# Front of an eight-core attention, pooling and linear-attention layer: order of transfers, x in pieces, and who rounds the w_v chunks

**Trace summary.** The page is one execution under the profiler, slowest core; times in us unless marked ns, Lnnn a source line. Parts: engine busy times, 40 slices in busy tenths (PEclk is TensorE's granted clock), DMA queues, the critical chain, the costliest instruction groups (busy, mean ns, idle before and its releaser), DMA issues.

```text
span 240.6 us, 3768 instructions; the slowest of 8 cores (234.5 to 240.6 us)
## 1 busy us (share of the span) xinstructions
PE 225.4 (94%) x1325; PEld 199.4 (83%) x1325; DVE 181.9 (76%) x331; ACT 123.2 (51%) x233; POOL 174.5 (73%) x161
## 2 busy tenths in 40 slices
PE   7699999999999999999899999953999999999994
PEld 6488888999689899999789989943788888999773
DVE  0499996249999999999999999999459895551122
ACT  2665583054566776536583749960525464522210
POOL 1589559879986996999997877899999998000020
PEclk9889999999999999999999999996559999999999
DMA  5999823853543354232334532661783996011002
GB/s 110 278 319 236 263 76 77 143 153 90 131 114 94 104 147 103 80 96 78 103 105 157 143 98 68 109 216 31 233 204 107 256 264 221 0 33 57 0 0 87
DMA packets 16899, 31.18 MB, mean 130 GB/s; under 512 B 2401, under 2 KB 9074, under 8 KB 16626
## 3 DMA queue, kind: packets, MB, share of 16 engines
q1 hardware_dynamic: 16882, 30.96, 46.8%
HBM read 30.43 MB, written 0.52 MB: 129 GB/s over the span
## 4 chain that ended last, share of the span: by engine, by line
DVE 48%; PE 43%; issue 4%; DMA 2%; ACT 1%; SPq 0%; DVEq 0%; ACTq 0%
DVE relus L1068 17%; PE ps L382 9%; PE ps L383 8%; PE ps L384 8%; PE ps L675 5%; PE ps L654 4%; DVE a_tok L1075 3%; DVE cand L1088 3%; DVE ksq L1029 3%; DVE scores L1058 2%; DVE xu_lo L1141 2%; PE ps L718 2%; PE ps L644 2%; PE ps L677 2%; DMA x_raw<-in_xT 2%
## 5 line engine op out<-in xcount | busy, mean ns | idle before, releaser
L1252 POOL TENSOR_TENSOR own_lo<-raw,own_hi 128x384 fp32r<-128x384 f32 (+2 forms) x40 | 52.8, 1335 | 11.7 <-ACT own_hi L795 11.3
L1068 DVE TENSOR_SCALAR_CACHE_REDUCE relus<-scores,cand 128x1024 uint8<-128x1024 f32 x32 | 40.6, 1269 | 0.0
L795 ACT ACTIVATE own_hi<-raw 128x384 fp32r<-128x384 f32 (+2 forms) x40 | 22.9, 579 | 14.0 <-PE ps L384 8.0
L675 PE MATMUL ps<-kd,xu_hi 128*128 128x384 f32 x56 | 21.2, 429 | 6.5 <-DVE xu_lo L1141 6.3
L382 PE MATMUL ps<-wa_hi,hT_hi 128*128 128x468 f32 x64 | 24.7, 385 | 1.9 <-DVE hT_lo L1012 1.9
L383 PE MATMUL ps<-wa_lo,hT_hi 128*128 128x468 f32 x64 | 24.8, 387 | 0.0
L384 PE MATMUL ps<-wa_hi,hT_lo 128*128 128x468 f32 x64 | 24.6, 384 | 0.0
L1141 DVE SCALAR_TENSOR_TENSOR xu_lo<-xu_raw,rstd,xu_hi 128x512 fp32r<-128x512 f32 x14 | 18.9, 1357 | 5.7 <-ACT xu_hi L846 5.7
L1012 DVE SCALAR_TENSOR_TENSOR hT_lo<-x_raw,norm_g,hT_hi 128x512 fp32r<-128x512 f32 x16 | 15.0, 936 | 8.3 <-ACT hT_hi L764 8.3
L1361 POOL TENSOR_TENSOR wo_lo<-wo_raw,wo_hi 128x1024 fp32r<-128x1024 f32 x8 | 20.4, 2545 | 0.7
L382 PE MATMUL ps<-wg_hi,hT_hi 128*128 128x288 f32 x64 | 19.3, 301 | 0.3 <-PE ps L384 0.2
(11 more groups left out here) (240 smaller groups left out, 675.1 us busy)
## 6 DMA issues: line engine op xcount, KB each, us to landing
x_raw<-in_xT SPq DMA_DIRECT2D x16, 256.0 KB, 5.5
raw<-in_w_own SPq DMA_DIRECT2D x16, 256.0 KB, 2.7
wo_raw<-in_w_out SPq DMA_DIRECT2D x8, 512.0 KB, 5.4
xu_raw<-in_x SPq DMA_DIRECT2D x14, 256.0 KB, 5.6
raw<-in_w_a SPq DMA_DIRECT2D x8, 234.0 KB, 4.8
raw<-in_w_own SPq DMA_DIRECT2D x8, 224.0 KB, 2.7
raw<-in_w_own SPq DMA_DIRECT2D x8, 192.0 KB, 2.5
raw<-in_w_gv SPq DMA_DIRECT2D x8, 192.0 KB, 2.5
```

The lines of the kernel that those rows point to most:

```text
L675: mm(bank[c][:, 0:2 * GKW], xu_hi[:, i % 2, tiles(c)], flat(kd[:, t, :, :]), start=first, stop=final, skip_group_check=True)
L795: run(own_hi[m % RING][:, 0:own_width(m)], raw[:, i % RAW, 0:own_width(m)], ACT.Copy).then_inc(own_rounded, 1)
L1068: link(vec.tensor_scalar(out=seen[:, 0:S], in0=scores[:, :], scalar1=threshold, scalar2=None, op0=op, op1=ALU.add, accum_out=cnt[:, :]))
L1252: gp.tensor_tensor(own_lo[m % RING][:, 0:width], raw[:, (NSHARED + m) % RAW, 0:width], own_hi[m % RING][:, 0:width].bitcast(F32), ALU.subt ...
```

**Old kernel.**

| | before |
|---|---|
| time, median of 3 runs | 243.75 us (243.36 to 244.51) |
| the profiled execution's own time | 242.32 us |
| its span on the slowest core (core 5) | 240.6 us |
| spans of the eight cores | 234.5 to 240.6 us |
| busy: TensorE matmul | 225.4 us, 94% |
| busy: VectorE | 181.9 us, 76% |
| busy: GpSimd | 174.5 us, 73% |
| busy: ScalarE | 123.2 us, 51% |
| chain of waits that ended last | VectorE 48%, TensorE 43%, issue 4%, DMA 2% |

**Computes.**

```python
def hybrid_layer(x, norm_g, w_in, ...):
    h = rms_norm(x, norm_g)
    proj = h @ w_in
    (aq, ak, av, az, iq, ik, iw, pu, pz, gq, gk, gv, gg, gz) = split_columns(proj)
    q = rms_norm(aq, att_q_gain) * (ATT_HEAD_DIM ** -0.5)
    k = rms_norm(ak, att_k_gain)
    # scores of the indexer: relu(iq . ik), summed over 4 heads with weights iw;
    # the 256 best keys of each query are attended to
    ya = sparse_attention(q, k, av, iq, ik, iw * IDX_HEADS ** -0.5) * silu(az)
    yb = pool_mixer(pu, pool_w, pool_scale) * silu(pz)
    glog = log_sigmoid(gg @ gla_w_gate + gla_b_gate) / GLA_TAU
    yc = rms_norm(gla_chunked(gq, gk, gv, glog), gla_out_gain) * silu(gz)
    return x + concatenate([ya, yb, yc]) @ w_out
```

**Modification.** The first chunk of x comes in four pieces of 256 columns, and norm_g's transfer is issued by ScalarE. w_a's first chunk is rounded by ScalarE and its rest is made by VectorE. Three w_g loads are issued ahead of w_iq, and the small constants go between the other five. ScalarE rounds the eight w_v chunks, before it waits for `rstd`; GpSimd takes their rests, six of them before the power for `rstd` and two behind it. The first own chunk is rounded ahead of the dots, the next two between them. Square sums of the first chunk come after the rounding of all its pieces.

```diff
--- before.py
+++ after.py
@@ -56,6 +56,9 @@
 OWN_FIRST = [2 * s if s < T else 2 * T + 3 * (s - T) for s in range(SLOTS + 1)]
 assert NOWN == OWN_FIRST[SLOTS]
 RAW, RING, XRAW = 3, 3, 4
+FIRST = 4
+PIECES = [(0, n * S // FIRST, (n + 1) * S // FIRST) for n in range(FIRST)]
+PIECES += [(k, 512 * half, 512 * half + 512) for k in range(1, K) for half in range(2)]
 NORMS_IN = {1: (0, 1), 2: (2, 3), 4: (4, 5), 6: (6, 7)}
 NORM_AT = (4, 5, 7, 8, 12, 13, 16, 17)
 
@@ -237,6 +240,9 @@
 
         first_in, const_in, band_in, wpd_in, scale_in = (sem(n) for n in ("first_in", "const_in", "band_in", "wpd_in", "scale_in"))
         xT_in = [sem(f"xT_in{i}") for i in range(8)]
+        first_x = [sem(f"first_x{n}") for n in range(FIRST)]
+        w0_rounded, w0_split = sem("w0_rounded"), sem("w0_split")
+        wv_rounded = sem("wv_rounded")
         w_in = [sem(f"w_in{i}") for i in range(RAW)]
         xu_in = [sem(f"xu_in{i}") for i in range(XRAW)]
         iq_in, gv_in, res_in, out_out = (sem(n) for n in ("iq_in", "gv_in", "res_in", "out_out"))
@@ -296,12 +302,18 @@
         def own_width(m):
             return OWN_W[m // K]
 
+        def pieces(i):
+
+            return FIRST // 2 * (i + 1) if i < 2 else FIRST + i - 1
+
         @block.sync
         def _(sp):
             def load_w(i):
 
-                if i >= RAW:
-                    sp.wait_ge(w_ready, i - RAW + 1)
+                if i == RAW:
+                    sp.wait_ge(w0_split, 1)
+                elif i > RAW:
+                    sp.wait_ge(w_ready, i - RAW)
                 if i < NSHARED:
                     b, k = i // K, i % K
                     src = d[("w_a", "w_g", "w_v")[b]][:, k, :]
@@ -321,22 +333,27 @@
                 t, half = STATE_TILES[i % (T - 1)], i // (T - 1)
                 sp.dma_start(xu_raw[:, i % XRAW, :], d["x"][tiles(t), XW * half:XW * (half + 1)]).then_inc(xu_in[i % XRAW], 16)
 
-            sp.dma_start(norm_g[:, :], d["norm_g"]).then_inc(first_in, 16)
-            for k in range(K):
+            beside = ([("const", const[:, :])], [("w_gate", wg[GP:GP + RANK, :]), ("b_gate", wg[GP + RANK:GP + RANK + 1, :])],
+                      [("valid", valid[:, :])], [("qgain", qgain[:, :]), ("kgain", kgain[:, :])], [("gain_o", gain_o[:, :])])
+            load_w(0)
+            for n, (_, first, end) in enumerate(PIECES[:FIRST]):
+                sp.dma_start(x_raw[:, first // 512, first % 512:first % 512 + end - first],
+                             d["xT"][0:P, first:end]).then_inc(first_x[n], 16)
+            for k in range(1, K):
                 load_w(k)
                 for half in range(2):
                     i = 2 * k + half
                     if i >= 8:
-                        sp.wait_ge(hT_ready, i - 7)
+                        sp.wait_ge(hT_ready, pieces(i - 8))
                         sp.wait_ge(x_squared, i - 7)
                     sp.dma_start(x_raw[:, i % 8, :], d["xT"][k * P:(k + 1) * P, 512 * half:512 * half + 512]).then_inc(xT_in[i % 8], 16)
+            for i in range(K, K + RAW):
+                load_w(i)
             sp.dma_start(w_iq[:, :, :], d["w_iq"]).then_inc(iq_in, 16)
-            for i in range(K, 2 * K):
+            for i in range(K + RAW, 2 * K):
                 load_w(i)
-            for name, dst in (("const", const[:, :]), ("qgain", qgain[:, :]), ("kgain", kgain[:, :]), ("gain_o", gain_o[:, :]),
-                              ("w_gate", wg[GP:GP + RANK, :]), ("b_gate", wg[GP + RANK:GP + RANK + 1, :]),
-                              ("valid", valid[:, :])):
-                sp.dma_start(dst, d[name]).then_inc(const_in, 16)
+                for name, dst in beside[i - K - RAW]:
+                    sp.dma_start(dst, d[name]).then_inc(const_in, 16)
             for i in range(2 * K, 3 * K):
                 load_w(i)
             load_own(0, 3)
@@ -391,10 +408,15 @@
 
 
             for k in range(K):
-                pe.wait_ge(w_ready, k + 1)
+                if k == 0:
+                    pe.wait_ge(w0_split, 1)
+                else:
+                    pe.wait_ge(w_ready, k)
                 for t in range(T):
-                    if t % 4 == 0:
-                        pe.wait_ge(hT_ready, 2 * k + t // 4 + 1)
+                    if k == 0 and t % 2 == 0:
+                        pe.wait_ge(hT_ready, t // 2 + 1)
+                    elif t % 4 == 0:
+                        pe.wait_ge(hT_ready, pieces(2 * k + t // 4))
                     last = three(bank[t][:, 0:WA], hT_hi[:, k, tiles(t)], hT_lo[:, k, tiles(t)], wa_hi[:, k, :], wa_lo[:, k, :],
                                  k == 0, k == K - 1)
                     if k == K - 1:
@@ -434,7 +456,7 @@
                 if k == 0 and b >= 2:
 
                     pe.wait_ge(own_kept, b - 1)
-                pe.wait_ge(w_ready, NSHARED + m + 1)
+                pe.wait_ge(w_ready, NSHARED + m)
                 hi, lo = own_hi[m % RING], own_lo[m % RING]
                 last = three(bank[2 + b % 2][:, 0:OWN_W[b]], hT_hi[:, k, tiles(OWN)], hT_lo[:, k, tiles(OWN)],
                              hi[:, 0:OWN_W[b]], lo[:, 0:OWN_W[b]], k == 0, k == K - 1)
@@ -454,7 +476,7 @@
                 if s >= 2 and first == 0:
                     pe.wait_ge(b_kept, s - 1)
                 w_hi, w_lo = ((wg_hi, wg_lo), (wv_hi, wv_lo))[s // T]
-                pe.wait_ge(w_ready, (2 + s // T) * K)
+                pe.wait_ge(w_ready, (2 + s // T) * K - 1)
                 for k in range(first, end):
                     last = three(bank[s % 2][:, 0:WB], hT_hi[:, k, tiles(t)], hT_lo[:, k, tiles(t)], w_hi[:, k, :], w_lo[:, k, :],
                                  k == 0, k == K - 1)
@@ -755,26 +777,45 @@
             run = nc.scalar.activation
 
 
+            act.dma_start(norm_g[:, :], d["norm_g"]).then_inc(first_in, 16)
             run(rsum[:, 0:1], nc.const_aps.tensor(0.0, [P, 1]), ACT.Copy)
 
+            act.wait_ge(w_in[0], 16)
+            run(wa_hi[:, 0, :], raw[:, 0, 0:WA], ACT.Copy).then_inc(w0_rounded, 1)
             act.wait_ge(first_in, 16)
+            for n, (_, first, end) in enumerate(PIECES[:FIRST]):
+                act.wait_ge(first_x[n], 16)
+                run(hT_hi[:, 0, first:end], flat(x_raw[:, 0:2, :])[:, first:end], ACT.Copy, scale=norm_g[:, 0:1]).then_inc(hi_ready, 1)
             for i in range(2 * K):
                 k, cols = i // 2, slice(512 * (i % 2), 512 * (i % 2) + 512)
-                act.wait_ge(xT_in[i % 8], 16 * (i // 8 + 1))
-                run(hT_hi[:, k, cols], x_raw[:, i % 8, :], ACT.Copy, scale=norm_g[:, k:k + 1]).then_inc(hi_ready, 1)
+                if k:
+                    act.wait_ge(xT_in[i % 8], 16 if i < 10 else 32)
+                    run(hT_hi[:, k, cols], x_raw[:, i % 8, :], ACT.Copy, scale=norm_g[:, k:k + 1]).then_inc(hi_ready, 1)
                 if i >= 4:
                     act.wait_ge(sq_added, i - 1)
                 run(sq_sum[:, cols] if k == 0 else x_sq[:, i % 2, :], x_raw[:, i % 8, :], ACT.Square).then_inc(x_squared, 1)
 
             act.wait_ge(iq_in, 16)
-            act.wait_ge(hT_ready, 2 * K)
+            act.wait_ge(hT_ready, len(PIECES))
             act.wait_ge(sq_added, 2 * K)
             run(flat(wiq_hi[:, :, :]), flat(w_iq[:, :, :]), ACT.Copy).then_inc(wiq_rounded, 1)
+            for i in range(2 * K, 3 * K):
+                act.wait_ge(w_in[i % RAW], 16 * (i // RAW + 1))
+                run(wv_hi[:, i % K, :], raw[:, i % RAW, 0:WB], ACT.Copy).then_inc(wv_rounded, 1)
+            def round_own(m):
+
+                if m >= RING:
+                    act.wait_ge(own_used, m - RING + 1)
+                else:
+                    act.wait_ge(wiq_split, 1)
+                i = NSHARED + m
+                act.wait_ge(w_in[i % RAW], 16 * (i // RAW + 1))
+                run(own_hi[m % RING][:, 0:own_width(m)], raw[:, i % RAW, 0:own_width(m)], ACT.Copy).then_inc(own_rounded, 1)
+
             act.wait_ge(rstd_ready, 1)
             for t in range(T):
                 act.wait_ge(a_made, t + 1)
                 run(a_tok[:, t, :], bank[t][:, 0:WA], ACT.Copy, scale=rstd[:, t:t + 1]).then_inc(a_kept, 1)
-
             r_own = rstd[:, OWN:OWN + 1]
             act.wait_ge(iq_made, 1)
             run(iq_tok[:, :], bank[0][:, 0:IH * IDIM], ACT.Copy, scale=r_own).then_inc(iq_kept, 1)
@@ -783,16 +824,7 @@
                 run(ik_hi[0:IDIM, 512 * half:512 * half + 512], bank[2 + half][0:IDIM, :], ACT.Copy).then_inc(ik_rounded, 1)
             act.wait_ge(iqT_made, 1)
             run(flat(iq_hi[0:IDIM, :, :]), bank[4][0:IDIM, :], ACT.Copy).then_inc(iq_rounded, 1)
-
-            def round_own(m):
-
-                if m >= RING:
-                    act.wait_ge(own_used, m - RING + 1)
-                else:
-                    act.wait_ge(iq_made, 1)
-                i = NSHARED + m
-                act.wait_ge(w_in[i % RAW], 16 * (i // RAW + 1))
-                run(own_hi[m % RING][:, 0:own_width(m)], raw[:, i % RAW, 0:own_width(m)], ACT.Copy).then_inc(own_rounded, 1)
```

(33 more changed lines are left out.)

**After the run.** Slower: a run takes 2.3% more time than it did.

| | before | changed |
|---|---|---|
| time, median of 4 runs | 243.56 us (242.17 to 244.51) | 248.89 us (247.52 to 249.80) |
| ratio to before | | 1.0234, 95% interval 1.016 to 1.0308 |
| span of the slowest core | 240.6 us | 246.7 us |
| spans of the eight cores | 234.5 to 240.6 us | 243.3 to 246.7 us |

The change makes the kernel 5.3 us slower. Times are medians of all executions, while ratios and intervals compare only those that ran in the faster of the chip's two states. The profiled execution of the changed kernel took 248.62 us, and its slowest core is core 2. Before, cores 2 and 5 both took 240.6 us: the busy times before are those of core 2, the rows of the timeline before are those of core 5.

What follows compares the result with a forecast made beforehand. TensorE was taken to set the pace until 55 us, with row scaling as second gate. Delay 5.0 - 1.6 - 0.6 = 2.8 us, the front's 1.5 us swallowed, gave 246.5 us, range 241.8 to 249.3.

Steps and rivals of the forecast that it cites:

- the gain of the front: TensorE's first matmuls: quarter pieces of x and w_a's split first chunk start it about 1.9 us earlier, about 1.5 kept.
- The delay: Row scaling on ScalarE: a_tok starts 5 us later, behind eight w_v roundings and GpSimd's six rests before the power.
- the end of w_g: GpSimd's eight w_g chunks, put ahead of w_iq, begin near 29 us and end near 44.
- The stretch of w_v behind w_g: Three raw buffers keep w_v near 1.3 us a chunk; its last rounding on ScalarE ends near 54.3 us.
- The relief on the way to the dots: Between row scaling and dots: less contention for VectorE, with GpSimd done early, returns about 1.6 us; dots 3.4 us late.
- The give-back later: After the dots: 0.6 us comes back through GpSimd's lighter load.
- The way to the other side: w_v rounded before 48 us, scaling not delayed, the front's 1.5 us kept: 242.0 us; faster was given 0.30.

**Why the prediction was right, and which of its terms were off.**

**The cause was as forecast.** The forecast said that row scaling on ScalarE would start about 5 us late, behind all eight w_v roundings and behind GpSimd's power, and that this would swallow the gain of the front. Measured: scaling starts at 56.60 us instead of 49.26, TensorE waits 6.7 us for it, and the kernel takes 248.89 us instead of 243.56, ratio 1.0234 (1.016 to 1.0308). With the w_v part undone it takes 0.9961 of before (0.9914 to 1.0008), and scaling starts at 49.04. With the w_v part alone on the kernel before it took 251.02 us in one run, beside 243.89. With the same roundings still on ScalarE, but five of them behind the scaling and the power first on GpSimd, it takes 0.9942 of before (0.9913 to 0.9971). So the main cause of the loss is the place of the w_v work: on ScalarE the eight roundings, and on GpSimd six rests and then the power, stand ahead of row scaling. With the power alone put back ahead of the rests it took 250.44 us in one run, so ScalarE's order is enough by itself. The cause is neither the order of transfers nor the amount of work moved.

**The delay was put at 5 us and was 7.3 us.** What made it short was the end of w_g. Its eight splits on GpSimd were to run from near 29 to near 44 us; they ran from 29.84 to 47.30, 17.5 us for the 15.0 us of before. Of the 2.5 us, three waits for transfers make 1.6 (0.28, 1.13 and 0.18 us), and five rests of about 1.12 us beside VectorE's work on x, where three were so long before, make 0.7. The last rounding of w_g took 2.26 us where the others took 0.43 to 0.97, but that is no part of the difference, since the kernel before has such a rounding too:

```profile
41.69 2.47 POOL L1245 TENSOR_SCALAR wg_hi<-raw 128x288 fp32r<-128x288 f32 x1
```

Both long roundings lie beside VectorE's 2.56 us subtraction for wiq (41.31 to 43.87 before, 43.55 to 46.11 in the changed kernel). The Trainium skill, page "SBUF — State Buffer", section "SBUF: two separate sides", says that VectorE operations with two SBUF inputs and GpSimd share a port pair, an exclusive lock held for the whole instruction; the 2.26 us agrees.

The stretch of w_v behind w_g was sized about right. The load of the third w_v chunk waits for the last w_g split; from the third rounding at 49.50 to the eighth at 56.25 the pace was 6.75 / 5 = 1.35 us a chunk, for 1.3 forecast. From the end of w_g to the end of the last rounding the forecast let 10.3 us pass, and it took 9.4 (47.30 to 56.69), because the first two chunks were loaded while w_g was still being split. So w_g ended 3.3 us later than forecast, 0.9 us was won back, and the delay came out 2.4 us too short.

**The relief on the way to the dots came and was spent on TensorE's clock.** The forecast let the dots, TensorE's first matmuls of the indexer's scores, come only 3.4 us late; they came 7.1 us late (66.10 for 59.00). From the first matmuls that read `a_tok` to the dots it took 3.8 us instead of 5.1 (62.32 to 66.10; 53.91 to 59.00), a relief of 1.3 us for the 1.6 forecast: three of the first four of VectorE's squares of keys fell from about 1.1 to 0.55 us, with GpSimd nearly idle. But TensorE had stood still for 6.7 us, and its 24 matmuls of 256 columns for wiq then came 0.213 us apart instead of 0.12: 57.29 to 62.32, 5.03 us instead of 2.85. These rows of before show the end of the same stage:

```profile
53.80 0.28 PE L384 MATMUL ps<-wiq_hi,hT_lo 128*128 128x256 f32 x1
53.91 1.03 PE L422 MATMUL ps<-const,a_tok 128*80 128x128 f32 x8
```

The windows of the changed kernel around it; columns are window, length, busy us with counts of TensorE, weight loads, VectorE, ScalarE, GpSimd, then granted clock, share and GB/s of the transfers:

```profile
50.60:57.30 6.70, 0.01 (x1) 0.02 (x1) 0.03 (x1) 2.82 (x7) 5.35 (x7) 0.84 0.47 108
57.30:62.20 4.90, 4.90 (x24) 4.90 (x24) 4.34 (x8) 3.73 (x7) 1.17 (x3) 0.52 0.40 109
62.20:66.10 3.90, 3.90 (x33) 3.74 (x31) 3.22 (x5) 2.40 (x5) 1.01 (x1) 1.00 0.00 0
```

The granted clock was 0.52, the lower level of 1.2 GHz, right behind the wait, and back at 1.00 when the stage was over. The Trainium skill, page "TensorE: Matmul & The Clock Gate", section "What's actually happening", names these two levels and says that the array is throttled unless activity releases it; the trace agrees. The stage took 2.2 us longer by it. Not all of this reached the dots, as the matmuls behind it need `a_tok`, which was complete only at 61.02: from the start of scaling to those matmuls it was 5.7 us instead of 4.7, 1.1 us more. The forecast priced the wait and left this out. The three terms, 7.3 + 1.1 - 1.3, give the 7.1 us.

**The give-back later was put at 0.6 us and was about 0.2 us, like for like.** The 7.1 us are against core 5 of before, and against it only 6.0 us are left at the last output tile (243.50 for 237.50). But that core was itself slowed in between, its granted clock 0.53 from 62 to 80 us, where core 2 had 1.00. Core 2 of before against core 2 of the changed kernel (scaling, dots, last output tile):

```profile
50.56 4.44 ACT L776 ACTIVATE a_tok<-ps,rstd 128x468 f32<-128x468 f32 x8 [9.33 <-PE ps L384]
59.81 0.49 PE L382 MATMUL ps<-ik_hi,iq_hi 64*128 64x512 f32 x1 [0.20 <-DVE iq_lo L1046]
237.38 0.75 DVE L1230 TENSOR_TENSOR outb<-ps,x_own 128x256 f32<-128x256 f32 x2 [1.34 <-PE ps L384]
```

```profile
243.50 0.76 DVE L1269 TENSOR_TENSOR outb<-ps,x_own 128x256 f32<-128x256 f32 x2 [1.34 <-PE ps L401]
```

Scaling is 6.0 us late, the dots 6.3, VectorE's search for the threshold 5.9 (79.8 for 73.9) and the last tile 6.1. The forecast's sum was 5.0 - 1.6 - 0.6 = 2.8 us; on core 2 it is 6.0 + 0.3 - 0.2 = 6.1 us between the two profiled executions, and 5.3 us between the medians. So the cause was right, and the sum was short by about half: the delay was larger, and what was to come back did not.

**The front gave less than the forecast let it keep.** The forecast let TensorE start 1.9 us earlier and keep 1.5 us of it. It did start 2.18 us earlier (6.20 for 8.38), but the fourth piece of x was taken up by ScalarE only at 8.72, after 2.25 us of waiting, and the second chunk's rest ended at 12.53. The second chunk's matmuls start 0.8 us earlier than before (12.68, for 8.38 and 24 matmuls at 0.2125 us), and the stage ends 0.6 us earlier. In the changed kernel even this is lost in the wait for row scaling; with the w_v part undone it leaves the 0.4% that the interval cannot tell from none.

**The way to the other side was possible, but not with this order.** The forecast named 242.0 us if w_v were rounded before 48 us, ahead of the scaling. Only two chunks were in the changed kernel. With three chunks rounded ahead of the scaling and five behind it, the kernel reached 242.34 us, close to that number by another way.

**What to carry to other kernels.**

Before work is moved to an engine that idles, look at what stands behind its new place in that engine's program: eight operations of 0.45 us cost some 7 us here (one run, 251.02 us beside 243.89 with this part alone), because each waits for a transfer and all stood ahead of the one operation that TensorE needs. Put work with slack behind the operation that others wait for. And when a forecast makes TensorE wait for some microseconds, price the matmuls right behind the wait at the lower clock too.

**What the hardware showed beyond the expected.**

- Four pieces of x of 128 KB, issued within 1.84 us in one queue, did not land evenly: ScalarE took the third at 5.97 and waited until 8.72 for the fourth.
- A wait of TensorE of 1.2 us before the dots left the first matmuls behind it at 0.23 us for 512 columns, full speed, in the kernel before (from 60 to 66 us the granted clock on that core was 0.65, so it fell afterwards; what it fell for was not tried); in the changed kernel, after 6.7 us, the next 21 came at half speed, 0.213 us for 256 columns. With the w_v part alone, the same pace behind a wait of 6.84 us. With three roundings ahead of scaling and five behind it, the wait was 0.97 us and the granted clock of the wiq matmuls behind it 1.00 (51.8 to 54.9).
- A core with a lower granted clock in mid-kernel can end sooner. With the w_v part undone, six cores had a granted clock of 0.57 to 0.66 from 60 to 80 us, waited at most 1.7 us in all at the late wait for `xu_lo`, and ended at 233.5 to 235.2 us. The two cores that kept 1.00 waited 6.4 and 6.5 us there and ended at 239.5 and 239.9. The kernel before shows the same on seven cores; core 5 is the exception, with 0.53 from 62 to 80 us, hardly any late wait, and 240.6 us, as its clock fell to 0.50 from 170 to 180 us all the same, where the three cores that ended early kept 1.00. What links the two was not tried.
